# The low part of every fourth weight unit on GpSimd, in a two-block transformer kernel

## Chip, cores and metric

One core of one Trainium2 chip. The metric is the device time of one execution in microseconds. The kernel before takes 3888.52 us (median of two runs, 3886.29 and 3890.76).

## What is computed

Two models in a row on x of 512 tokens by 1024 features, all in float32. The first has two layers; each adds three gated branches (differential attention, latent attention, attention to a memory of 256 tokens) and an MLP with a squared ReLU of 4096 features. The second has one layer: a state-space scan in both directions (SSD), a delta-rule scan (RWKV-7) and a gated recurrence (HGRN-2), each gated and added, then a SwiGLU MLP of 2816 features.

```python
for l in range(2):
    h = rmsnorm(x, g_mix[l])
    dq, dk, dv, c_q, c_kv_kr, xq, gate_logits = split(h @ w_in[l])
    x = x + (gated sum of the three branches) @ w_out[l]
    x = x + relu(rmsnorm(x, g_mlp[l]) @ w_mlp1[l]) ** 2 @ w_mlp2[l]
p = rmsnorm_2(x, norm1_w) @ w_in_2
x = x + (gated sum of SSD, RWKV-7 and HGRN-2) @ w_out_2
h_gate, h_up = split(rmsnorm_2(x, norm2_w) @ ffn_w_in)
x = x + (silu(h_gate) * h_up) @ ffn_w_down
```

## The kernel before, in words

Every large product is made in three passes. A weight w is split into a high part, w rounded to fp32r, and a low part, w minus the high part, also fp32r; the activations are split in the same way, and each tile of the product is high times high, high times low and low times high, accumulated in a PSUM bank (`Tokens`, lines 353 to 355, with the activations as the stationary operand, and `Features`, lines 434 to 436, with the weights as the stationary operand).

`Stream` brings the weights. They come in loads of up to 128 x 2048 values (1 MB), in a ring of three places (`BLOCKS = 3`) in the tile `weights`; a load is one DMA from SP's queue, issued when the last unit of the load three before it has been used. A load is cut into units of up to 128 x 1024, most often two to a load; there are 520 units in the program, numbered in the order of the loads. For each unit ScalarE (ACT) makes the high part with one copy from `weights` to `weights_high` (`Stream.act`, line 289 in the profile), and VectorE (DVE) then makes the low part in place, `weights` minus `weights_high` written back over `weights` as fp32r (`Stream.dve`, lines 295 and 296; the profile shows it as line 296). TensorE waits for the low part of a unit ahead of its first matmul with it, 24 matmuls of 512 columns in a full unit.

The order of everything is written by `Plan`. Each stage is given times on a common scale, whose unit is about a quarter of a weight unit's product; every engine walks the same sorted list of steps and emits its own part of each, so that each engine's queue is in the plan's order and nothing is reordered later. `Tokens` and `Features` are the stages that use the stream. At the first step of unit u they call `stream.act` and `stream.dve` for all units up to u + 3 (`AHEAD = 3`), so ACT and DVE have the parts of a coming unit in their queues between the steps of head norms, attention and scans. An engine that has come to such a part waits there in order: DVE for the high part, ACT for the load.

Beside the products run, at the times that the plan gives them: the head norms (`HeadNorm`, DVE lines 719 to 749), differential attention (DVE lines 1006 to 1026, ACT line 995; it works on two score banks), the state-space scan (DVE lines 2170 to 2223, PE lines 2090 to 2122), the delta rule (PE line 2338) and the gated recurrence.

GpSimd (POOL) has work in one place only. `GatedRecurrence.scores_pool` makes, for each of 14 levels, the differences of cumulated logarithms with two subtractions (lines 2800 and 2801, 128 x 1024 each). ACT takes the exponential of a level (line 2815), DVE scales it (lines 2851 and 2852), PE multiplies it (line 2760), and DVE keeps the masked scores from the banks (line 2863). Level n is begun on POOL when PE is done with level n - 3. In the kernel before, `Block2.pool` calls this function directly, so POOL runs through its levels as fast as its waits let it, outside the plan. The call in `Program.pool` is to the second block alone.

Of the kernel before, what the change touches and what calls it, by code (L numbers as in the profile page):

```python
# [7 lines left out]
F32 = mybir.dt.float32  # L8
# [3 lines left out]
ALU = mybir.AluOpType  # L12
# [9 lines left out]
NT = S // P  # L22
# [34 lines left out]
AHEAD = 3  # L57
# [13 lines left out]
class Lane:  # L71
# [3 lines left out]
    def __init__(self, c, name, engine):  # L75
        self.c, self.name, self.e = c, name, engine
        self.told, self.seen, self.end = {}, {}, None
# [119 lines left out]
class Stage:  # L197


    n = 0  # L200
# [2 lines left out]
        for _ in range(self.n):  # L203
            yield

    pe = act = dve = sp = idle


class Plan:
# [32 lines left out]
class Stream:  # L242
# [4 lines left out]
    def __init__(self, c):  # L247
        self.c = c
        self.loads, self.units, self.issued = [], [], 0
        self.at = {"act": 0, "dve": 0}  # L250

    def features(self, src):

# [31 lines left out]
    def act(self, n):  # L285
        ac, c = self.c.ac, self.c
        for u in range(self.at["act"], min(n, len(self.units))):
            ac.wait_ge("weights", self.units[u][0])
            ac.e.activation(self.part(c.w_high_r, u), self.part(c.w_raw, u), ACT.Copy).then_inc(*ac.tell("high", u))  # L289
            self.at["act"] = u + 1  # L290

    def dve(self, n):
        ve, c = self.c.ve, self.c
        for u in range(self.at["dve"], min(n, len(self.units))):
            ve.wait_ge("high", u)
            ve.e.tensor_tensor(self.part(c.w_raw_r, u), self.part(c.w_raw, u), self.part(c.w_high_r, u).bitcast(F32),  # L296
                               ALU.subtract).then_inc(*ve.tell("low", u))
            self.at["dve"] = u + 1

    def sp(self, u):  # L300

        sp, c = self.c.sp, self.c
        for load in range(self.issued, min(self.units[u][0] + BLOCKS, len(self.loads))):
            src, k, cols, _ = self.loads[load]
            if load >= BLOCKS:
                sp.wait_ge("used", self.loads[load - BLOCKS][3])
            sp.e.dma_start(self.view(c.w_raw, load), src.rearrange("(k p) n -> p k n", p=P)).then_inc(
                *sp.tell(f"weights{load % BLOCKS}", load, by=16))
            c.values[("weights", load)] = c.values[(f"weights{load % BLOCKS}", load)]
            self.issued = load + 1  # L310


class Tokens(Stage):
# [75 lines left out]
    def dve(self):  # L389
        for n, u, t, first, final in self.steps():  # L390
# [3 lines left out]
                self.sink.dve(t, (self.tag, t), self.c.slots[(self.tag, t)][:, 0:self.cols])  # L394
            yield

    def done(self, t=None):
        return [("emptied", self.tag, j) for j in (range(self.tiles) if t is None else (t,))]

# [14 lines left out]
class Features(Stage):  # L414
# [37 lines left out]
    def dve(self):  # L452
        for f, u in self.units:
            for j in range(self.steps):
# [3 lines left out]
                    self.c.stream.dve(u + 1 + AHEAD)  # L458
                yield


    def sp(self):
        for f, u in self.units:
# [306 lines left out]
class SharedKey(Stage):  # L770


    n = 1
# [336 lines left out]
class MergedSplit(Stage):  # L1110


    n = KD
# [113 lines left out]
class Load(Stage):  # L1227


    n = 1  # L1230
# [17 lines left out]
class Tables(Stage):  # L1248


    n = 6
# [52 lines left out]
class Gains(Stage):  # L1304
# [3 lines left out]
    n = 2  # L1308
# [41 lines left out]
class Layer1:  # L1350
# [290 lines left out]
    def dve(self):  # L1641
        self.plan.run(lambda stage: stage.dve())
        self.c.ve.stamp(f"{self.l} end")


class Constants2(Stage):

# [49 lines left out]
    n = 2  # L1697
# [111 lines left out]
class Fetch(Stage):  # L1809


    n = 1
# [164 lines left out]
class ConvolutionEnd(Stage):  # L1977


    n = 1  # L1980
# [564 lines left out]
class DeltaPrep(Stage):  # L2545


    n = 12
# [91 lines left out]
class DeltaNorm(Stage):  # L2640


    n = 12
# [94 lines left out]
class GatedRecurrence(Stage):  # L2738
# [45 lines left out]
            yield  # L2784
        yield

    def scores_pool(self):
        gp = self.c.gp
        gp.wait_ge("cumulated", 1, HH - 1)
        gp.wait_all(self.free)  # L2790
        for n in range(len(self.levels)):
            d, lev, size, e_, late, early = self.level(n)
            cu, e4 = self.cut(self.cum[d], size), self.cut(e_, size)
            at = size - 1 if d == 0 else 0
            ref = cu[:, :, early, at:at + 1].broadcast_to([P, 4 * S // (2 * size), size])
            if n >= 3:
                gp.wait_ge("filled", "level", n - 3, NT - 1)
            else:
                gp.wait_ge("filled", "own", NT - 1)
            gp.e.tensor_tensor(e4[:, :, late, :], cu[:, :, late, :], ref, ALU.subtract).then_inc(*gp.step())  # L2800
            gp.e.tensor_tensor(e4[:, :, early, :], ref, cu[:, :, early, :], ALU.subtract).then_inc(*gp.tell("level_logs", n))

    def scores_act(self):
        ac = self.c.ac
        yield
        for d in range(2):
            ac.wait_ge("forget", d)
            ac.wait_all(self.free)
            ac.e.activation(self.cum[d], self.cum[d], ACT.Ln).then_inc(*ac.tell("log_forget", d))
        yield  # L2810
        yield
        for n in range(len(self.levels)):
            e_ = self.decays[n % 3]
            ac.wait_ge("level_logs", n)
            ac.e.activation(e_, e_, ACT.Exp).then_inc(*ac.tell("level_decay", n))
            yield
        yield
        yield
# [177 lines left out]
class RecurrenceNorm(Stage):  # L2996


    n = 10
# [154 lines left out]
class FirstGates(Stage):  # L3154


    n = 1
# [9 lines left out]
class GateY(Stage):  # L3167


    n = NT  # L3170
# [37 lines left out]
class Block2:  # L3208
# [184 lines left out]
                                      ALU.mult).then_inc(*ve.tell("final", t))  # L3393

    def pool(self):
        self.hgrn.scores_pool()


class Program:
# [35 lines left out]
        self.block2.dve()  # L3435

    def pool(self):
        self.block2.pool()

    def sp(self):  # L3440
# [96 lines left out]
```

## Time and profile before

| what | value |
|---|---|
| median of two runs | 3888.52 us (3886.29 to 3890.76) |
| the profiled execution, its own time | 3889.53 us |
| its span, first to last instruction | 3888.2 us |
| mean granted TensorE clock | 0.956 |
| instructions | 55065 |

The profile shows one execution. "Busy" is the time in which an engine had an instruction under way; matmuls overlap in the pipeline, so their mean durations are longer than their distance. The granted clock is a share of full speed. In the chain that ended last each piece is followed back to what released it; "issue" is time in which the engine waited for nothing that the profile shows, among it the wait for the instruction ahead on the same engine.

### The profile page before, as it was taken

What the parts mean: (1) busy time and instruction counts of PE and PEld (TensorE: products, weight loads), DVE (VectorE), ACT (ScalarE), POOL (GpSimd) and SP (SyncE); (2) the same over time, 40 slices, a digit from 0 to 9 for tenths busy, and PEclk for the clock granted to TensorE, in tenths of its full rate; (3) what the DMA queues carried; (4) which work ended last, traced back from release to release, by engine and by line L of the source; (5) the groups of instructions that cost most, each with busy time, mean ns of one, the idle gap of its engine ahead of it and who ended that gap; (6) DMA issues with size and microseconds to landing.
All of it is one profiled execution on the core that took longest, in us unless ns stands there. A gap on an engine that the chain in (4) does not pass through costs nothing.

```text
span 3888.2 us, 55065 instructions
## 1 busy us (share of the span) xinstructions
PE 3526.3 (91%) x23128; PEld 2901.2 (75%) x23128; DVE 2021.7 (52%) x3605; ACT 1390.1 (36%) x2447; POOL 61.6 (2%) x32
## 2 busy tenths in 40 slices
PE   7879899999989888899899978998899989889997
PEld 6657678788877667688788857776788868768886
DVE  5666653444436656644444356654655568644433
ACT  4345443342224455443333232223322245223221
POOL 0000000000000000000000000000000024000000
PEclk9989999999999999999999988998999999989999
DMA  3211122322232111123233231224110213232232
GB/s 120 65 56 55 33 76 98 98 81 95 96 106 87 62 60 39 49 76 113 82 98 98 98 87 53 82 82 140 38 33 19 95 58 120 92 119 76 98 98 81
DMA packets 260877, 312.16 MB, mean 80 GB/s; under 512 B 45124, under 2 KB 189508, under 8 KB 260632
## 3 DMA queue, kind: packets, MB, share of 16 engines
q1 hardware_dynamic: 258616, 301.70, 24.4%
q10 hardware_dynamic: 2016, 6.95, 0.5%
q8 instruction: 184, 3.01, 0.3%
q14 instruction: 61, 0.50, 0.0%
HBM read 285.03 MB, written 23.59 MB: 79 GB/s over the span
## 4 chain that ended last, share of the span: by engine, by line
PE 48%; DVE 9%; ACT 3%; issue 2%; DMA 1%; SPq 1%; POOL 0%; ACTq 0%; DVEq 0%; POOLq 0%
PE banks L434 8%; PE banks L436 8%; PE banks L435 8%; PE banks L2338 5%; PE banks L353 4%; PE banks L355 4%; PE banks L354 4%; PE banks L2760 1%; PE banks L539 1%; DVE weights_r L296 1%; PE banks L2122 1%; DMA weights<-in_w_in 1%; DVE probabilities L1946 1%; ACT weights_high_r L289 1%; PE banks L2090 1%
## 5 line engine op out<-in xcount | busy, mean ns | idle before, releaser
L296 DVE TENSOR_TENSOR weights_r<-weights,weights_high_r 128x1024 fp32r<-128x1024 f32 (+2 forms) x520 | 602.3, 1163 | 839.3 <-ACT weights_high_r L289 838.1
L434 PE MATMUL banks<-h_T_hi,weights_high_r 128*128 128x512 f32 x1840 | 750.2, 408 | 23.6 <-DVE h_T_lo L567 9.9
L436 PE MATMUL banks<-h_T_hi,weights_r 128*128 128x512 f32 x1840 | 727.2, 395 | 0.0
L435 PE MATMUL banks<-h_T_lo,weights_high_r 128*128 128x512 f32 x1840 | 726.9, 395 | 0.0
L289 ACT ACTIVATE weights_high_r<-weights 128x1024 fp32r<-128x1024 f32 (+2 forms) x520 | 509.8, 991 | 514.7 <-DMA weights<-in_w_mlp 246.2
L434 PEld LDWEIGHTS banks<-h_T_hi,weights_high_r 128*128 128x128 f32 x1840 | 351.8, 191 | 113.6 <-issue 35.2
L436 PEld LDWEIGHTS banks<-h_T_hi,weights_r 128*128 128x128 f32 x1840 | 351.2, 191 | 76.0
L435 PEld LDWEIGHTS banks<-h_T_lo,weights_high_r 128*128 128x128 f32 x1840 | 352.3, 191 | 71.8 <-issue 3.1
L353 PE MATMUL banks<-weights_high_r,h_T_hi 128*128 128x512 f32 (+3 forms) x704 | 294.3, 418 | 20.1 <-DVE weights_r L296 5.0
L355 PE MATMUL banks<-weights_high_r,h_T_lo 128*128 128x512 f32 (+3 forms) x704 | 270.1, 384 | 0.0
L354 PE MATMUL banks<-weights_r,h_T_hi 128*128 128x512 f32 (+3 forms) x704 | 269.3, 383 | 0.0
L353 PE MATMUL banks<-weights_high_r,cellsM_r 128*128 128x512 f32 (+1 forms) x464 | 183.5, 395 | 16.3 <-ACT cellsC L488 13.7
L354 PE MATMUL banks<-weights_r,cellsM_r 128*128 128x512 f32 (+1 forms) x464 | 180.5, 389 | 0.0
L353 PEld LDWEIGHTS banks<-weights_high_r,h_T_hi 128*128 128x128 f32 x704 | 139.8, 199 | 51.8 <-issue 16.4
L355 PE MATMUL banks<-weights_high_r,cellsC_r 128*128 128x512 f32 x432 | 169.6, 393 | 0.0
L354 PEld LDWEIGHTS banks<-weights_r,h_T_hi 128*128 128x128 f32 x704 | 140.1, 199 | 23.1 <-issue 4.2
L355 PEld LDWEIGHTS banks<-weights_high_r,h_T_lo 128*128 128x128 f32 x704 | 139.1, 198 | 23.6
L353 PE MATMUL banks<-weights_high_r,cellsE_r 128*128 128x512 f32 x384 | 150.3, 391 | 3.7 <-DVE cellsS L3131 3.7
L354 PE MATMUL banks<-weights_r,cellsE_r 128*128 128x512 f32 x384 | 150.3, 391 | 0.0
L355 PE MATMUL banks<-weights_high_r,cellsB_r 128*128 128x512 f32 x384 | 149.5, 389 | 0.0
L995 ACT ACTIVATE probabilities<-banks,softmax_stats 128x128 f32<-128x128 f32 (+3 forms) x128 | 66.3, 523 | 175.5 <-DVE softmax_stats L1026 175.5
L353 PEld LDWEIGHTS banks<-weights_high_r,cellsM_r 128*128 128x128 f32 x464 | 88.5, 191 | 37.2 <-issue 16.0
(537 smaller groups left out, 5641.7 us busy)
## 6 DMA issues: line engine op xcount, KB each, us to landing
weights<-in_w_in SPq DMA_DIRECT2D x91, 1024.0 KB, 5.2
weights<-in_w_mlp SPq DMA_DIRECT2D x64, 1024.0 KB, 5.3
weights<-in_ffn_w_in SPq DMA_DIRECT2D x22, 1024.0 KB, 5.1
weights<-in_w_out SPq DMA_DIRECT2D x12, 1024.0 KB, 5.0
weights<-in_ffn_w_down SPq DMA_DIRECT2D x10, 1024.0 KB, 4.9
weights<-in_w_mem_kv SPq DMA_DIRECT2D x8, 1024.0 KB, 5.0
weights<-in_w_diff_o SPq DMA_DIRECT2D x8, 1024.0 KB, 5.2
weights<-in_w_mla_o SPq DMA_DIRECT2D x8, 512.0 KB, 3.4
```

Of the source, the lines that this page charges most:

```text
L289: ac.e.activation(self.part(c.w_high_r, u), self.part(c.w_raw, u), ACT.Copy).then_inc(*ac.tell("high", u))
L296: ve.e.tensor_tensor(self.part(c.w_raw_r, u), self.part(c.w_raw, u), self.part(c.w_high_r, u).bitcast(F32), ALU.subtract).then_inc(*ve.tel ...
L353: pe.e.matmul(out, lhsT=hi[k][:, tok], rhs=wh[:, j, :], start=(k == 0), stop=False)
L354: pe.e.matmul(out, lhsT=hi[k][:, tok], rhs=wl[:, j, :], start=False, stop=False)
L355: mm = pe.e.matmul(out, lhsT=lo[k][:, tok], rhs=wh[:, j, :], start=False, stop=last)
L434: pe.e.matmul(bank[:, :], lhsT=wh[:, k, :], rhs=hi[k], start=(k == 0), stop=False)
L435: pe.e.matmul(bank[:, :], lhsT=wh[:, k, :], rhs=lo[k], start=False, stop=False)
L436: mm = pe.e.matmul(bank[:, :], lhsT=wl[:, k, :], rhs=hi[k], start=False, stop=(k == self.chunks - 1))
L539: mm = pe.e.transpose(bank[0:m, at:at + rows], src, c.ident[0:rows, 0:rows])
L995: ac.e.activation(self.p(n, j)[:, 0:keys], c.slots[(self.tag, f"scores {j}", n)][:, 0:keys], ACT.Exp, bias=st[:, j:j + 1], accum_out=st[:, ...
L1946: ve.e.scalar_tensor_tensor(u, x[:, j:S + j], cw[:, 12 * j + f:12 * j + f + 1], u, ALU.mult, ALU.add).then_inc(*(ve.tell("conv_sum", f) if ...
L2338: mm = pe.e.matmul(bank[h, f * RC:(f + 1) * RC], lhsT=lhsT[h, f, :], rhs=right, start=(n == 0), stop=(n == len(terms) - 1))
```

## The change

The low parts of the units whose number leaves 3 when divided by 4 (130 of 520) are made by GpSimd; VectorE makes the others. `Stream` gets one function, `lows`, that both engines use; each passes over the units that aren't its own. The mark that TensorE waits for is set by whichever engine made the unit. All stages get a `pool` part (idle in most), GpSimd walks the plan in both layers of the first block and in the second, and the level logs of the gated recurrence become steps of the plan there: three steps of waiting, one step for each level, then as many steps as the other engines have.

```diff
-    pe = act = dve = sp = idle
+    pe = act = dve = pool = sp = idle
...
+    def lows(self, lane, name, n, mine):
+        c = self.c
+        for u in range(self.at[name], min(n, len(self.units))):
+            if u % 4 in mine:
+                lane.wait_ge("high", u)
+                lane.e.tensor_tensor(self.part(c.w_raw_r, u), self.part(c.w_raw, u), self.part(c.w_high_r, u).bitcast(F32),
+                                     ALU.subtract).then_inc(*lane.tell(f"low_{name}", u))
+                c.values[("low", u)] = lane.end
+            self.at[name] = u + 1
+
     def dve(self, n):
-        ve, c = self.c.ve, self.c
-        for u in range(self.at["dve"], min(n, len(self.units))):
-            ve.wait_ge("high", u)
-            ve.e.tensor_tensor(self.part(c.w_raw_r, u), self.part(c.w_raw, u), self.part(c.w_high_r, u).bitcast(F32),
-                               ALU.subtract).then_inc(*ve.tell("low", u))
-            self.at["dve"] = u + 1
+        self.lows(self.c.ve, "dve", n, (0, 1, 2))
+
+    def pool(self, n):
+        self.lows(self.c.gp, "pool", n, (3,))
...
# Tokens (Features in the same way, with u + 1 + AHEAD)
+    def pool(self):
+        for n, u, t, first, final in self.steps():
+            if first:
+                self.c.stream.pool(self.ahead(n, u))
+            yield
...
# GatedRecurrence
-    def scores_pool(self):
+    def pool(self):
         gp = self.c.gp
+        for _ in range(3):
+            yield
         gp.wait_ge("cumulated", 1, HH - 1)
...
             gp.e.tensor_tensor(e4[:, :, early, :], ref, cu[:, :, early, :], ALU.subtract).then_inc(*gp.tell("level_logs", n))
+            yield
+        for _ in range(2 + 3 * NT):
+            yield
...
# Block2 (Layer1 gets the same function), and Program.pool calls both layers ahead of the second block
     def pool(self):
-        self.hgrn.scores_pool()
+        self.plan.run(lambda stage: stage.pool())
```

## Rows read from the trace of the kernel before

**Rows 1.** The page: busy time of each engine; the chain that ended last, by engine.
```profile
PE 3526.3 (91%) x23128; PEld 2901.2 (75%) x23128; DVE 2021.7 (52%) x3605; ACT 1390.1 (36%) x2447; POOL 61.6 (2%) x32
...
PE 48%; DVE 9%; ACT 3%; issue 2%; DMA 1%; SPq 1%; POOL 0%; ACTq 0%; DVEq 0%; POOLq 0%
```

**Rows 2.** Windows: busy us (x instructions) of PE, PEld, DVE, ACT, POOL; granted clock; DMA.
```profile
1000.00:1100.00 100.00, 100.00 (x443) 82.87 (x442) 41.02 (x46) 27.50 (x34) 0.00 (x0) 1.00 0.28 95
1500.00:1600.00 100.00, 87.83 (x460) 66.36 (x458) 62.66 (x146) 50.78 (x132) 0.00 (x0) 0.97 0.10 32
```

**Rows 3.** The page: the costliest group, and the DMAs of one weight matrix.
```profile
L296 DVE TENSOR_TENSOR weights_r<-weights,weights_high_r 128x1024 fp32r<-128x1024 f32 (+2 forms) x520 | 602.3, 1163 | 839.3 <-ACT weights_high_r L289 838.1
...
weights<-in_w_mlp SPq DMA_DIRECT2D x64, 1024.0 KB, 5.3
```

**Rows 4.** Line 296 over the whole span: who waited for it (us, times).
```profile
  PEld banks L353: 10.8, 5
  PEld banks L434: 9.9, 4
```

**Rows 5.** Line 296 in the stretches 100:560, 1200:1670 and 2350:3450.
```profile
L296 DVE TENSOR_TENSOR weights_r<-weights,weights_high_r x55: 557/1226/1228, 98.8 to 559.1; 128x1024 fp32r<-128x1024 f32 x43, 128x512 fp32r<-128x512 f32 x8, 128x768 fp32r<-128x768 f32 x2, 128x384 fp32r<-128x384 f32 x2
...
L296 DVE TENSOR_TENSOR weights_r<-weights,weights_high_r x56: 557/1225/1228, 1201.8 to 1668.1; 128x1024 fp32r<-128x1024 f32 x44, 128x512 fp32r<-128x512 f32 x8, 128x768 fp32r<-128x768 f32 x2, 128x384 fp32r<-128x384 f32 x2
...
L296 DVE TENSOR_TENSOR weights_r<-weights,weights_high_r x99: 214/1220/2446, 2350.2 to 3449.5; 128x1024 fp32r<-128x1024 f32 x79, 128x512 fp32r<-128x512 f32 x16, 128x64 fp32r<-128x64 f32 x4
```

**Rows 6.** Timeline of POOL (start us, us taken), stretch 3200:3251.
```profile
3201.44 1.89 POOL L2801 TENSOR_TENSOR cellsC<-cellsE 128x1024 f32<-128x1024 f32 x1
...
3226.53 1.90 POOL L2800 TENSOR_TENSOR cellsC<-cellsE 128x1024 f32<-128x1024 f32 x1 [5.24 <-PE banks L2760]
...
3244.58 3.29 POOL L2800 TENSOR_TENSOR cellsC<-cellsE 128x1024 f32<-128x1024 f32 x1 [5.28 <-PE banks L2760]
3247.83 2.87 POOL L2801 TENSOR_TENSOR cellsC<-cellsE 128x1024 f32<-128x1024 f32 x1
```

**Rows 7.** Timeline of DVE in the same stretch.
```profile
3202.35 2.06 DVE L296 TENSOR_TENSOR weights_r<-weights,weights_high_r 128x1024 fp32r<-128x1024 f32 x1 [2.22 <-ACT weights_high_r L289]
3204.34 1.21 DVE L2851 TENSOR_TENSOR cellsC<-cellsA,cellsC 128x1024 f32<-128x1024 f32 x1
...
3226.48 0.74 DVE L2863 COPY_PREDICATED probabilities<-small,banks 128x512 f32<-128x512 uint32 x1 [0.16 <-PE banks L2760]
...
3245.54 3.41 DVE L2852 TENSOR_TENSOR cellsC<-cellsM,cellsC 128x1024 f32<-128x1024 f32 x1
```

**Rows 8.** The chain that ended last, by line, over the whole span.
```profile
by line: PE banks L434 7.8%; PE banks L436 7.5%; PE banks L435 7.5%; PE banks L2338 5.4%; PE banks L353 4.2%; PE banks L355 4.1%; PE banks L354 4.1%; issue 1.9%; PE banks L2760 1.4%; PE banks L539 1.0%; DVE weights_r L296 0.9%; PE banks L21
```

**Rows 9.** Line 296 in that chain: the first piece, one ACT-bound piece, the last.
```profile
1390.17 0.35 DVE weights_r L296
...
1562.56 0.96 ACT weights_high_r L289
...
1563.54 0.04 DVE weights_r L296
1563.57 1.11 issue
...
3444.15 0.03 DVE weights_r L296
```

**Rows 10.** The same chain, stretch 2451:2454.
```profile
2451.56 1.22 DVE weights_r L296
2452.78 0.61 DVE cellsE L2177
2453.44 1.11 PE banks L2122 x8
```

**Rows 11.** Timeline of PE: the products of one level.
```profile
3213.68 2.50 PE L2760 MATMUL banks<-cellsC 128*128 128x128 f32 x21
```

**Rows 12.** Timeline of DVE: the last instruction of line 296.
```profile
3850.73 1.22 DVE L296 TENSOR_TENSOR weights_r<-weights,weights_high_r 128x1024 fp32r<-128x1024 f32 x1 [6.87 <-ACT weights_high_r L289]
```

More of the change, by code:

```diff
@@ L249, in __init__ @@
         self.loads, self.units, self.issued = [], [], 0
-        self.at = {"act": 0, "dve": 0}
+        self.at = {"act": 0, "dve": 0, "pool": 0}
     def features(self, src):
@@ L458, in dve @@
                     self.c.stream.dve(u + 1 + AHEAD)
+                yield
+    def pool(self):
+        for f, u in self.units:
+            for j in range(self.steps):
+                if j == 0:
+                    self.c.stream.pool(u + 1 + AHEAD)
                 yield
@@ L1643, in dve, with pool @@
         self.c.ve.stamp(f"{self.l} end")
+    def pool(self):
+        self.plan.run(lambda stage: stage.pool())
 class Constants2(Stage):
@@ L2785, in scores_pe, with pool @@
         yield
-    def scores_pool(self):
+    def pool(self):
         gp = self.c.gp
+        for _ in range(3):
+            yield
         gp.wait_ge("cumulated", 1, HH - 1)
@@ L2801, in scores_pool @@
             gp.e.tensor_tensor(e4[:, :, early, :], ref, cu[:, :, early, :], ALU.subtract).then_inc(*gp.tell("level_logs", n))
+            yield
+        for _ in range(2 + 3 * NT):
+            yield
     def scores_act(self):
@@ L3395, in pool @@
     def pool(self):
-        self.hgrn.scores_pool()
+        self.plan.run(lambda stage: stage.pool())
 class Program:
@@ L3437, in pool @@
     def pool(self):
+        for layer in self.layers:
+            layer.pool()
         self.block2.pool()
```

## The prediction

> **What bounds the kernel now.** I read the page first. TensorE (PE) is busy 91% of the span, DVE 52%, ACT 36% and POOL 2%; the chain that ended last is 48% PE and 9% DVE, and it is followed only back to about 1378 us, so its shares are of 65% of the span [rows 1]. Then I cut the span into windows. In the long products PE is at 100% with DVE at 41%; in the attention stretch PE is at 88% and DVE at 63% [rows 2]. So there are two kinds of stretch. In the first, PE is the bound and nothing that DVE sheds can be seen. The second kind is where layer 0 and layer 1 make heads and attention (100 to 560, 1200 to 1670) and where the second block scans (2350 to 3450); there PE waits now and then for short chains through DVE and ACT. The granted clock is 1.00 in the one window and 0.97 in the other, so I put no term of its own on the clock.
>
> **What the weights' low parts cost now.** Line 296 is 520 instructions and 602 us of DVE, mean 1.16 us; DVE stood idle 838 us before them, waiting in its queue for ACT's high part [rows 3]. The products hardly wait for a low part itself: the two largest entries are 10.8 and 9.9 us in all [rows 4]. The cover in the long products: 443 matmuls in 100 us are 0.226 us each, so a unit of 24 takes 5.4 us and a load of two units 10.8 [rows 2]. A load is issued when the third load before it is used up, two loads or 21.7 us ahead of need; less 5.3 us of DMA [rows 3], two high parts of about 1.0 and a low part of 1.2, some 13 us are left. A low part may be several us slower there and PE won't see it.
>
> **What the change moves.** 130 of the 520 instructions go to POOL: 130 x 1.16 = 151 us less DVE, 130 more on POOL. 55, 56 and 99 of the 520 lie in the three sensitive stretches [rows 5], 210 in all, so 52 of the moved ones; the other 78 lie under PE at 100% and cost or bring nothing.
>
> The trace has no POOL instruction on weights. The nearest is the pair at lines 2800 and 2801, also 128x1024 f32, also a subtraction: 1.89 us when it runs alone, up to 3.29 when it meets DVE [rows 6]. I take 1.89 of pure work; the bounds are 1.22 (DVE's own, [rows 10]) and 3.29, and for a form that the trace lacks (fp32r written by POOL) I double 1.89 to 3.8 for the range.
>
> What happens when they meet is to be seen in rows 6 and 7. POOL's line 2801 starts at 3201.44 and is over at 3203.33; DVE's line 296 starts at 3202.35 and takes 2.06 instead of 1.22, which is the rest of POOL's time plus its own. At 3245.54 DVE's line 2852 takes 3.41 beside a POOL instruction that takes 3.29; that is one waiting wholly for the other, in turns. DVE's line 2863, which reads banks, takes its usual 0.74 while POOL is at work at 3226.5 [rows 6, 7]. So a DVE instruction with two inputs in SBUF and a POOL instruction that reads SBUF are serial, and one DVE instruction that reads a bank isn't touched. Where the neighbours are of the first kind, the move replaces 1.22 us by 1.89 in the same queue.
>
> The Trainium skill, Perfetto Trace Analysis, "Optimizing Scalar/DVE Operations", says that the two share an SBUF read port, "so offloading operations between those two might not help". By that rule alone the gain term below would be nought and the sum 27 us higher. The trace bears it out where DVE has both inputs in SBUF, and not at line 2863, which takes 0.74 us beside POOL. The Trainium skill, GPSIMD Engine Reference, "Performance versus the Vector engine", gives 4497 ns for a tensor_tensor of 2048 elements; half of it, an estimate of 2.25 us, would make the two lock terms below 6 us larger. The row has 1.89, and the row is used.
>
> **Gain: what leaves the chain.** Line 296 is 0.9% of 3888 = 35 us of the chain [rows 8]. It has 48 pieces there, from 1390 to 3444 us; 18 of them are stubs, behind which the rest of the instruction stands as "issue" and ahead of which stands ACT's high part, because DVE waits for it in order: 0.96 + 0.04 + 1.11 us [rows 9]. 18 x 2.0 = 36 us more, 71 in all. Layer 0, which the chain doesn't reach, does the same work as layer 1, whose 20 pieces (7 full, 13 stubs) are worth 7 x 1.2 + 13 x 2.1 = 36 us. Of these 107 us a quarter goes: -27 us. If the next chain lies close behind, it is less; the ends are -27 and 0.
>
> **Loss 1: moved units that were on the chain.** 48 + 20 = 68 pieces, a quarter is 17. The next instruction is often of the kind that has to wait: at 2452.78 it is line 2177 with two SBUF inputs, and PE waits for it at 2453.44 [rows 10]; in head norms it is lines 739 to 749. In attention it is small statistics and banks. I take 0.6 as the share: 17 x 0.6 x 1.89 = +19 us. Ends: 0 (POOL always finds DVE at banks) and 17 x 3.29 = 56.
>
> **Loss 2: moved units that were off the chain.** 52 - 17 = 35. DVE is on the chain 9% of 3888 = 350 us, nearly all of it in the sensitive 1390 us after 1378: a chance of 0.25. I take 0.7 as the share of its instructions there that have to wait as lines 296 and 2852 did, a choice between the ends; 35 x 0.25 x 0.7 x 1.89 = +12 us. Ends: 0 and 35 x 0.5 x 1.89 = 33.
>
> **Small terms.** The last unit has number 519, so it is a moved one, and PE waits for it at the end [rows 12]: 1.89 - 1.22 = +0.7. Two or three moved units at the start of a stage are waited for in the same way: +2 in all. POOL now comes to its level logs (lines 2800 and 2801) in the order of the plan, four times behind a low part of its own (units 415, 419, 423, 427). The pair is then up to 1.89 + 2.87 = 4.8 us late. The work hides this: DVE scales a level at 3204.34 and PE takes it at 3213.68, 9.3 less two instructions of 1.2 leaves 6.9 us [rows 7, 11]. I cost it at nothing; with that cover gone it is 4 x 4.8 = 19. ACT and DVE keep their order, SP's queue isn't touched, and nothing is queued on POOL but these logs. All waits added are for a high part that DVE would have waited for.
>
> **The sum.** -27 + 19 + 12 + 2 = +6 us on the profiled execution, 3889.5 us, so 3895.5. The median of the runs shown is 1.0 below that execution: 3894 us. That is no change within 2% (78 us), about what a measurement of this kernel can tell from no change.
>
> **Rivals.**
> *Relief without collision (faster).* POOL's low parts fall where DVE reads banks or idles, as it does 838 us before line 296, so both losses vanish: 3889.5 - 27 + 2 - 1 = 3864. For it: attention works on banks and statistics, 37% of DVE's time there is idle [rows 2]. Against: DVE is busiest just when a high part is ready, since ACT's queue feeds both. Chance 0.22.
>
> *The lock decides (slower).* POOL asks as soon as the high part is ready, in the middle of DVE's chain, and each of the 52 moved units holds that chain for 1.89 us: +98, less 27, +2: 3962; with half of the relief lost too, 3975. It decides from the point at which more than a third of the 52 meet DVE on the chain (27 / 1.89 = 14 pay back the gain, 17 to 20 turn it). For it: both meetings in rows 6 and 7. Against: DVE is on the chain a quarter of the time. Chance 0.08.
>
> *A POOL instruction on weights is much longer than on the logs.* At 3.8 us both losses double: +31, and +4 where PE waits itself: 3929. The 13 us of cover still hide it in the long products. Chance 0.12.
>
> *The order on POOL.* Level logs come late behind low parts and the cover of 6.9 us isn't there, or low parts are held behind the wait for a level: +19 on top, less what no longer collides: about 3905. Chance 0.05.
>
> **How the numbers follow.** The forecast, 3894, with its own range of 3880 to 3910, has a chance of 0.53; the rivals have 0.22, 0.08, 0.12 and 0.05. The range for 8 in 10 goes from 3858, 6 us beyond the first rival for a relief that runs on into the next chain, to 3935, which takes in the long instruction; the lock rival is left out. Faster by over 2% (under 3811) would need more than the whole of line 296 on the chain: 0.01. Slower by over 2% (over 3966) is the upper half of the lock rival: 0.03. Within 2%: 0.96.
>
> **What would show it right or wrong.** In the changed profile the POOL group of line 296's successor should have 130 instructions of 1.9 to 2.6 us mean, some 270 us; under 1.5 or over 3.5 would upset the losses. DVE should have 390 low parts, about 450 us, a few of them and of lines 739 to 749, 1011, 2170 and 2177 stretched to 2 us or more; if none is, the first rival holds. Windows of the long products should stay at PE 100% with the same count of matmuls. Attention (1200 to 1670) should end within 5 us of where it did; more than 15 us later in both layers would be the lock rival. Levels in the second block should stay as far apart as before; more is the POOL order.

## The result, and the profile after

The changed kernel takes 3910.5 us in the median (3897.7 to 3914.7), the kernel before 3888.1 (3883.2 to 3894.0) beside it: a ratio of 1.0053, with a 95% interval of 1.0040 to 1.0065. That is within 2%, and it is 22 us slower, where 6 had been forecast. The profiled execution took 3913.2 us, its span is 3911.9, its granted clock 0.953. (Line numbers behind the change lie higher: 296 is now 297, 353 is 361, 434 is 448, 624 is 644, 1943 and 1946 are 1966 and 1969, 2760 is 2783, 2800 and 2801 are 2825 and 2826.)

The page of the changed kernel has the busy times and the two groups that line 296 has become (busy us, mean ns, idle time ahead of them and its releaser):

```profile
PE 3534.4 (90%) x23128; PEld 2910.7 (74%) x23128; DVE 1971.1 (50%) x3475; ACT 1390.9 (36%) x2447; POOL 364.4 (9%) x162
...
L297 DVE TENSOR_TENSOR weights_r<-weights,weights_high_r 128x1024 fp32r<-128x1024 f32 (+5 forms) x390 | 455.7, 1171 | 753.8 <-ACT weights_high_r L289 753.0
...
L297 POOL TENSOR_TENSOR weights_r<-weights,weights_high_r 128x1024 fp32r<-128x1024 f32 (+2 forms) x130 | 296.9, 2284 | 3487.9 <-ACT weights_high_r L289 3487.9
```

The move was made as the diff says: 130 on POOL, 390 on DVE. But DVE lost only 2021.7 - 1971.1 = 51 us of busy time [rows 1], where 602.3 - 455.7 = 147 us of low parts left it [rows 3]. The other 96 us came back inside DVE's remaining instructions. Matched one by one with those of before, DVE's instructions other than low parts are 88 us longer, 59 of them by more than 0.1 us; in the relief kernel below, where POOL has no low parts, it is one.

The windows of the changed kernel, with the columns of [rows 2]:

```profile
1000.00:1100.00 100.00, 100.00 (x443) 82.89 (x442) 35.84 (x42) 27.86 (x35) 9.76 (x4) 1.00 0.30 100
1500.00:1600.00 100.00, 88.11 (x475) 67.29 (x473) 61.80 (x149) 51.38 (x138) 4.94 (x3) 0.98 0.14 43
```

The long product has the same 443 matmuls in 100 us at PE 100%, with four POOL instructions in it: hidden, as forecast. What the longer instructions are is to be seen in a head norm. The timeline of DVE in the changed kernel (start us, us taken):

```profile
274.80 0.17 DVE L642 TENSOR_TENSOR roots<-roots,small 128x16 f32<-128x16 f32 x1
275.00 2.28 DVE L644 SCALAR_TENSOR_TENSOR small<-roots 128x16 f32<-128x16 f32 x1
277.32 1.03 DVE L759 TENSOR_TENSOR cellsE<-cellsE,small 128x384 f32<-128x384 f32 x2
```

and the timeline of POOL:

```profile
274.87 2.38 POOL L297 TENSOR_TENSOR weights_r<-weights,weights_high_r 128x1024 fp32r<-128x1024 f32 x1 [32.79 <-ACT weights_high_r L289]
```

275.00 + 2.28 = 277.28 and 274.87 + 2.38 = 277.25: an instruction of 16 columns stood for the whole of POOL's. No view of waits has this, since DVE counts as busy; it shows as one instruction longer than its peers. The view of its line gives the shortest, median and longest, in ns; first the kernel before, then the one after:

```profile
L624 DVE SCALAR_TENSOR_TENSOR small<-roots x34: 160/175/193, 16.1 to 1893.6; 128x16 f32<-128x16 f32 x14, 128x4 f32<-128x4 f32 x8, 128x32 f32<-128x32 f32 x8, 128x2 f32<-128x2 f32 x2
```

```profile
L644 DVE SCALAR_TENSOR_TENSOR small<-roots x34: 161/174/2281, 16.0 to 1900.8; 128x16 f32<-128x16 f32 x14, 128x4 f32<-128x4 f32 x8, 128x32 f32<-128x32 f32 x8, 128x2 f32<-128x2 f32 x2
```

The Trainium skill, SBUF — State Buffer, "Who interferes with whom", calls what DVE and GpSimd share "an exclusive lock"; by that rule the two are serial, and the trace agrees, with 2.28 us for an instruction of 0.17. From here on "the lock" is short for this: a DVE instruction stands until POOL's is over.

Not every DVE instruction is held. In the changed kernel 117 DVE instructions other than low parts start well inside a POOL low part (over 0.05 us after its start and over 0.15 before its end). By what they read, and each matched with the same instruction before:

| DVE instruction | started inside | longer by over 0.1 us |
|---|---|---|
| two inputs, both in SBUF (TENSOR_TENSOR, SCALAR_TENSOR_TENSOR, the scan form) | 35 | 35 |
| one input in SBUF: TENSOR_SCALAR, CAST | 8 | 8 |
| one input in SBUF: TENSOR_REDUCE, RECIPROCAL | 10 | 0 |
| an input in the banks, of any kind | 64 | 0 |

So the meeting that [rows 6, 7] show for one instruction of each kind holds throughout: what reads a bank isn't touched. The repeat and the lock kernel and the last kernel below together have 99 of 103, 31 of 31, 0 of 50 and 0 of 208 in these four rows.

### The profile page after: what moved, and what is told of

It reads as the page before. It is cut to its first block, busy times and chain, and to the rows that moved or that the text cites. A ratio compares the mean times of both kernels' runs of the same rounds, so it can differ in the third digit from the quotient of the medians.

```text
span 3911.9 us, 55062 instructions
## 1 busy us (share of the span) xinstructions
PE 3534.4 (90%) x23128; PEld 2910.7 (74%) x23128; DVE 1971.1 (50%) x3475; ACT 1390.9 (36%) x2447; POOL 364.4 (9%) x162
## 4 chain that ended last, share of the span: by engine, by line
PE 66%; DVE 14%; ACT 5%; issue 4%; DMA 2%; SPq 1%; POOL 0%; DVEq 0%; ACTq 0%; POOLq 0%
PE banks L448 10%; PE banks L450 10%; PE banks L449 10%; PE banks L361 7%; PE banks L362 7%; PE banks L363 7%; PE banks L2361 5%; PE banks L559 2%; DMA weights<-in_w_in 2%; ACT weights_high_r L289 1%; DVE weights_r L297 1%; PE banks L889 1%; PE banks L876 1%; ACT probabilities L1015 1%; DVE probabilities L1969 1%
## 5 line engine op out<-in xcount | busy, mean ns | idle before, releaser
L297 DVE TENSOR_TENSOR weights_r<-weights,weights_high_r 128x1024 fp32r<-128x1024 f32 (+5 forms) x390 | 455.7, 1171 | 753.8 <-ACT weights_high_r L289 753.0
L297 POOL TENSOR_TENSOR weights_r<-weights,weights_high_r 128x1024 fp32r<-128x1024 f32 (+2 forms) x130 | 296.9, 2284 | 3487.9 <-ACT weights_high_r L289 3487.9
L1178 DVE TENSOR_TENSOR gate<-gate,banks 128x512 f32<-128x512 f32 x64 | 44.0, 688 | 162.6 <-ACT gate L1170 162.6
```

Source lines behind the costliest of these rows:

```text
L297: lane.e.tensor_tensor(self.part(c.w_raw_r, u), self.part(c.w_raw, u), self.part(c.w_high_r, u).bitcast(F32), ALU.subtract).then_inc(*lane ...
L1178: ve.e.tensor_tensor(y, y, got, ALU.mult).then_inc(*ve.frees(*key))
```

## Experiments

Each kernel was timed in five rounds against the kernel before. The first four repeat the change and put it into one part of the program at a time. All of this kind change one condition in `lows` of the changed kernel; only RANGE differs (and in the very last kernel below the units taken are the odd ones):

```diff
-            if u % 4 in mine:
+            if (u % 4 == 3 and (RANGE)) == (name == "pool"):
```

**The change again.**

> The changed kernel again, for a second trace. If its 22 us are a cost of the program, TensorE's matmuls fall behind those of the kernel before at the same places as in the first trace: some 4 us at 450 to 560, 7 to 9 at 2290 to 2350, 3 at 2787, 3 at 3200 to 3300 net, and the steps of 1.5 to 3 us at the norms (788, 1156, 1908, 2286). Steps that don't come again are chance. Ratio to before 1.0053 within 0.0015.

Measured: 3911.0 against 3889.05, ratio 1.0046 (1.0030 to 1.0062). The loss repeats, and in the same stretches (the table below).

**Heads and attention only**: units 16 to 71 and 184 to 239.

> Only the 28 moved units of the two stretches of heads and attention (units 16 to 71 and 184 to 239) are made by GpSimd, the other 102 by VectorE again. Lock theory (GpSimd holds VectorE's chains): +2 to +8 us on before. Relief theory: 0 to -10. Order theory (level logs come late on GpSimd): only what the plan's order costs by itself, 0 to +6.

Measured: 3885.8, ratio 0.9982 (0.9967 to 0.9998). The loss isn't there; if anything it is a small gain.

**The second block's scans only**: 340 to 451.

> Only the 28 moved units of the second block's convolution and scans (units 340 to 451). Lock theory: most of the 22 us, +12 to +18, with VectorE's tap line stretched from 3.1 to 5.1 us for four at about 2322. Relief theory: below nought.

Measured: 3912.6, ratio 1.0050 (1.0030 to 1.0070). These 28 moved units (of 130) carry the whole loss. By the medians it is +23 us, above the +12 to +18 expected; by the ratio's interval it is +12 to +27, so that excess isn't shown.

**All but these two.**

> Only the 74 moved units in the long products and at their norms. Lock theory: within 2 us of before, since TensorE is at 100% there with 13 us of cover. If it is 5 us or more slower, the steps at the norms (788, 1156, 1908, 2286) are real, and GpSimd costs something where TensorE waits for nothing of it, or the order on GpSimd does.

Measured: 3887.2, ratio 0.9992 (0.9978 to 1.0006). Nothing, as expected.

**Inside the scans**: units 340 to 391, from 2237 to 2718 us in the kernel before, under the state-space branch's convolution and its scan; and 404 to 431, from 3086 to 3307, under the levels of the gated recurrence.

> Only the 13 moved units of the second block's convolution and state-space scan (units 340 to 391). By the traces of the last four runs the scans' loss comes in three places. Lock theory: +10 to +14 us on before here (the convolution's taps and the scan's products have both inputs in SBUF and TensorE waits for them). If the loss is of the levels' order alone, this is within 3 us of before.

> Only the 7 moved units beside the gated recurrence's levels (units 404 to 431). Between 3140 and 3310 us the kernel with the scans' units moved fell 7 to 8 us behind: lock and order together +5 to +9 us on before.

Measured: 3909.4 against 3888.5, ratio 1.0049 (1.0037 to 1.0061), for the first, +21 us and so more than the +10 to +14 expected; 3894.4, ratio 1.0015 (1.0004 to 1.0027), for the second, +6 as expected. The parts add up: +21 and +6 here, -3 for heads and attention, -2 for the rest, together the +22 of the change (8 moved units between 340 and 451 are in none of these four).

What happens in the convolution: DVE takes a feature's taps (line 1969), then multiplies by the gate (1942), PE transposes the result, and the next feature follows. The changed kernel's timeline of DVE:

```profile
2320.82 0.55 DVE L1966 TENSOR_SCALAR probabilities<-probabilities,small 128x512 f32<-128x512 f32 x1 [1.63 <-ACT probabilities L1951]
2321.40 5.12 DVE L1969 SCALAR_TENSOR_TENSOR probabilities<-probabilities,small 128x512 f32<-128x512 f32 x4
2326.44 0.69 DVE L1942 TENSOR_TENSOR gate<-probabilities,gate 128x512 f32<-128x512 f32 x1
2331.05 0.55 DVE L1966 TENSOR_SCALAR probabilities<-probabilities,small 128x512 f32<-128x512 f32 x1 [3.93 <-ACT probabilities L1951]
```

of POOL and of PE:

```profile
2322.81 2.37 POOL L297 TENSOR_TENSOR weights_r<-weights,weights_high_r 128x1024 fp32r<-128x1024 f32 x1 [26.20 <-ACT weights_high_r L289]
```

```profile
2318.11 0.66 PE L559 MATMUL banks<-identity,gate 128*128 128x128 f32 x4 [0.94 <-DVE gate L1942]
...
2327.18 0.66 PE L559 MATMUL banks<-identity,gate 128*128 128x128 f32 x4 [2.93 <-DVE gate L1942]
```

and its windows behind that pause (columns as in [rows 2]; the third figure from the end is the granted clock):

```profile
2328.00:2330.00 2.00, 2.00 (x6) 1.59 (x5) 0.00 (x0) 0.00 (x0) 0.00 (x0) 0.50 0.05 12
2332.00:2334.00 2.00, 2.00 (x10) 1.68 (x9) 1.89 (x4) 0.48 (x1) 0.00 (x0) 1.00 0.00 0
```

The same feature in the kernel before, timeline of DVE:

```profile
2317.11 0.55 DVE L1943 TENSOR_SCALAR probabilities<-probabilities,small 128x512 f32<-128x512 f32 x1 [1.64 <-ACT probabilities L1928]
2317.69 3.12 DVE L1946 SCALAR_TENSOR_TENSOR probabilities<-probabilities,small 128x512 f32<-128x512 f32 x4
...
2321.93 1.22 DVE L296 TENSOR_TENSOR weights_r<-weights,weights_high_r 128x1024 fp32r<-128x1024 f32 x1
2324.18 0.55 DVE L1943 TENSOR_SCALAR probabilities<-probabilities,small 128x512 f32<-128x512 f32 x1 [1.03 <-ACT probabilities L1928]
```

Before, a feature takes 2324.18 - 2317.11 = 7.07 us, with the 1.22 of line 296 in a gap in which DVE would else idle. After, it takes 2331.05 - 2320.82 = 10.23. The taps take 5.12 instead of 3.12: one of them stood behind POOL for 2.0 us. PE's pause grew from 0.94 to 2.93, and behind it the granted clock fell to 0.50, 1.2 in place of 2.4 GHz: six matmuls in 2 us where the window at 1.00 has ten. So 2.0 of the 3.2 us are the lock, and the other 1.2 go with the lower clock: in the kernel before the granted clock is 1.00 throughout this feature.

**The levels' order undone.** The level logs come one step earlier in POOL's plan, ahead of its low part: first with units 404 to 431 only, then with the whole change.

```diff
-            yield
-        for _ in range(2 + 3 * NT):
+            if n:
+                yield
+        for _ in range(3 + 3 * NT):
```

> The same 7 units, but GpSimd has each level's logs one step earlier in its queue, ahead of the low part that stood before it. Order theory (the logs come late behind the low part): 4 us or more of the loss of the run before this one come back, and TensorE's wait for line 2880 (8.3 us between 3200 and 3330) is gone. Lock theory: the loss stays as it is, within 2 us.

> The changed kernel with all 130 units moved, and only the levels' logs one step earlier in GpSimd's queue. Order theory: 6 to 7 us of the 22 come back, +15 on before. Lock theory for the levels: +22 as it was.

Measured: 3887.8, ratio 0.9996 (0.9984 to 1.0007), 6.6 us less than without the edit; and 3902.7, ratio 1.0048 (1.0036 to 1.0060). The timeline of POOL in the changed kernel:

```profile
3203.48 2.36 POOL L297 TENSOR_TENSOR weights_r<-weights,weights_high_r 128x1024 fp32r<-128x1024 f32 x1 [7.25 <-ACT weights_high_r L289]
3205.80 2.82 POOL L2825 TENSOR_TENSOR cellsS<-cellsE 128x1024 f32<-128x1024 f32 x1
3208.59 2.87 POOL L2826 TENSOR_TENSOR cellsS<-cellsE 128x1024 f32<-128x1024 f32 x1
```

POOL stood 7.25 us for ACT's high part with two level logs behind it in its queue, and they start without a wait of their own. With the edit they come first (timeline of POOL, 404 to 431 only):

```profile
3212.92 1.98 POOL L2825 TENSOR_TENSOR cellsS<-cellsE 128x1024 f32<-128x1024 f32 x1 [5.13 <-PE banks L2783]
3214.86 1.89 POOL L2826 TENSOR_TENSOR cellsS<-cellsE 128x1024 f32<-128x1024 f32 x1
3216.71 2.38 POOL L297 TENSOR_TENSOR weights_r<-weights,weights_high_r 128x1024 fp32r<-128x1024 f32 x1
```

PE's waits from 3160 to 3330 in the changed kernel (us in total, times, longest), and below in the kernel with 404 to 431 and the edit:

```profile
PE banks L2783 <- DVE cellsC L2880: 5.0, 3, 2.7
PE banks L2783 <- DVE cellsS L2880: 3.1, 3, 1.4
```

```profile
PE banks L2783 <- DVE cellsC L2881: 2.1, 2, 1.7
```

The kernel with 404 to 431 and without the edit has 4.8 and 3.1 us in the same two rows, and the whole change with the edit has 2.7 in one. So the order theory holds for the levels: some 8 us of waits become 2.1 and 2.7, less but not gone as was expected. In the whole change the time comes down by 6 us against the change's (+16 on before, +15 expected), but the ratio moves by less than its interval, and by time alone that stays open.

**Relief without the lock.** Nobody makes the low part of every fourth unit; its second pass multiplies by the high part once more. PE waits for the high part of these units where it waited for the low one. The output lacks those low parts; the number and form of PE's, ACT's and the DMAs' instructions are unchanged.

```diff
-        return self.part(self.c.w_raw_r, u)
+        return self.part(self.c.w_high_r if u % 4 == 3 else self.c.w_raw_r, u)
...
+            elif u % 4 == 3:
+                c.values[("low", u)] = c.values[("high", u)]
...
-        self.lows(self.c.gp, "pool", n, (3,))
+        self.lows(self.c.gp, "pool", n, ())
```

> Nobody makes the low part of the 130 units: TensorE reads their high part in its place, so the product leaves out the low part of these weights and has the high one twice. VectorE is relieved of 130 instructions and GpSimd holds nothing: the relief alone. My sum had 27 us; with the heads and the long products within 4 us of before, I now expect -5 to -15. Lock theory: the rest up to +22 is what GpSimd's instructions cost.

**The lock without relief.** DVE makes all 520 low parts as before; POOL then subtracts the high part once more from every fourth, so the result lacks it twice, and PE waits for that too.

```diff
-            if u % 4 in mine:
+            if name == "pool" and u % 4 == 3:
+                lane.wait_ge("low", u)
...
+            elif name == "dve":
...
+                if u % 4 == 3:
+                    pe.wait_ge("low again", u)
```

> VectorE makes all 520 low parts as before, and GpSimd then takes the high part off those 130 once more, in the same form (two inputs in SBUF, written over the weights), so their low part is a high part too small; TensorE waits for GpSimd's. Nothing is relieved, everything is held. If relief (-42 us, measured) and lock add up to the changed kernel's +22, this kernel is about 64 us slower than before, at least 45. If it is under 25, relief and lock don't add, and part of the loss comes from elsewhere.

Measured: 3846.6, ratio 0.9887 (0.9873 to 0.9902), so -42 against 3888.5, where -5 to -15 had been expected; and 3959.6, ratio 1.0192 (1.0179 to 1.0205), +73 against 3886.3, near the 64 expected. The first expectation took the small loss in heads and attention for a small relief; by the table below both sides are large there and cancel. The two pages:

```profile
PE 3507.2 (91%) x23128; PEld 2890.9 (75%) x23128; DVE 1882.0 (49%) x3475; ACT 1391.4 (36%) x2447; POOL 60.9 (2%) x32
```

```profile
PE 3543.7 (89%) x23128; PEld 2912.2 (74%) x23128; DVE 2112.1 (53%) x3605; ACT 1390.0 (35%) x2447; POOL 366.2 (9%) x162
```

The relief kernel and the changed one have the same 3475 DVE instructions, so 1971.1 - 1882.0 = 89 us is DVE time spent behind POOL's 130 low parts; with 3605 on both sides, lock alone against before, it is 2112.1 - 2021.7 = 90. That is 0.7 us per low part moved. -42 + 73 = +31 is 9 us above the +22 of the change. They needn't add exactly: POOL's second subtraction comes after DVE's and PE waits for both, and in the relief kernel PE waits for no low part of these units at all. Which of these makes the 9 us was not tried. The lock kernel holds the levels' logs behind POOL's low parts as well, so its +73 is lock and order together.

**More of it where it doesn't hurt.** Every fourth unit outside 340 to 451, then every second one.

> 102 units moved, all but those of the convolution and the scans. The heads alone gave -3.3 us and the long products alone -1.9 (both near noise): if they add, -3 to -6 us on before.

> As the last, but every second unit is GpSimd's (204 units outside the scans). If relief outweighs the lock in heads and attention, about twice the gain, -8 us; if the lock is stronger there where two of GpSimd's instructions come close together, 0 to +10.

Measured: 3887.6, ratio 1.0005 (0.9993 to 1.0018), and 3884.3, ratio 0.9994 (0.9986 to 1.0003). Neither can be told from the kernel before, with 102 and with 204 units moved: the gains of 3 to 6 and of 8 us that were expected aren't there. No version clearly beats it.

The last one shows that the lock's price is one of place. Its page has

```profile
PE 3524.4 (91%) x23128; PEld 2903.1 (75%) x23128; DVE 1883.3 (49%) x3401; ACT 1391.1 (36%) x2447; POOL 527.8 (14%) x236
```

and matched one by one DVE's instructions other than low parts are 77 us longer than before, nearly as much as the change's 88, and the time is the same as before. That relief in heads and attention pays for it is argued from the two kernels above, not tried there.

**Where the time went**, stretch by stretch. The same matmul of the 23128 is found in each trace; the table says by how many us it starts later than in the kernel before. The last row is the part of the end's difference that goes with the clock: half of the time in which PE worked at 0.50, summed (111 us in the kernel before), less that 111. Counted as the union of PE's busy time it is 119, and the row differs by up to 3 us.

```
us in before   change  again  heads  scans  long  conv  levels  relief  lock
         560      3.3    5.4    2.2    5.2   3.3   3.9     4.6   -16.2  23.9
        1200      8.0   10.1    5.8    8.8   4.3   3.6     7.9   -17.2  28.1
        2290     10.8   13.0    8.1    9.2  10.5   9.5    14.7   -19.5  51.3
        2350     17.5   19.7    8.0   14.7  10.5  14.8    14.7   -19.5  52.5
        2700     18.0   21.0    2.8   15.8   0.0  13.7     5.1   -31.6  57.9
        3200     17.1   21.6    1.3   13.4  -1.0  20.5     0.5   -36.7  55.5
        3310     26.3   31.5    1.7   26.2  -0.9  20.8     9.4   -36.3  66.2
        3888     23.7   29.6   -0.5   22.9  -4.3  20.8     5.4   -41.3  71.8
of it clock       +10    +11      0      0    -7    +8      -3     -13   +16
```

Kernels in which nothing was moved in a stretch differ there too, by up to 10 us: single traces, so only what repeats over kernels is read. The clock row has that weakness too, as the second bullet shows. For it there are all runs: the mean granted clock is 0.9570 and 0.9575 in the kernel before (23 runs beside each kernel), 0.9597 in the relief kernel (4 runs) and 0.9510 in the lock kernel (4); in the repeated change it is 0.9534 (10) against 0.9561 (27). One less the clock, times the span, is the time lost to it with PE's idle time included: 155 us against 167, 194 against 165, and 182 against 171. In the trace of before PE works in 119 of 172 such us, so by my estimate -9 us of the relief's time, +20 of the lock's and +8 of the change's go with the clock.

- 2290 to 2350, the convolution: +5 to +7 in the four kernels of the table that have its moved units (change, again, scans, conv), 0 in those without. In the lock kernel, where POOL's part comes after DVE's own, it is +1.2.
- 2350 to 2700, the state-space scan: the trace of before was itself slow here, as the kernels without moved units gain 5 to 11 on it (heads, long, levels). That is its clock: long and levels gain 10 us here and have 10 us less of the clock term. Kernels with moved units here gain 1 at most or lose 1; with the clock term taken out they are 4 to 7 us slower than before (change, again, scans, conv), and long and levels are within 1. So the loss here is some 6. Of the +21 of units 340 to 391 alone these two stretches have some 11; the rest the traces don't place. DVE's line 2200 (2177 before) takes up to 2.86 us in it.
- 3200 to 3310, the levels: +9 to +13 where level units are moved and the logs are late, +0.7 and +1.2 in the two kernels with the logs ahead (not in the table), within 1 where no level unit is moved.
- Relief is earned in heads and attention: -16 in layer 0, 5 of it the clock, and -7 in layer 1 from 1200 to 1700. It is nought from 2290 to 2350, where DVE idles before each feature anyway. Of the 12 from 2350 to 2700, 11 are the slow clock of the trace of before.

## Why the prediction was right or wrong

**Right in sign and class, short in size, and near by luck in part.** The time lies inside the range of 3858 to 3935, and half a microsecond beyond the likeliest case's own, 3880 to 3910. The gain was short by 15 us and the losses by 33 to 42, and these two misses cancel in most. The long products cost nothing; the meetings are serial as read from [rows 6, 7]. Of the signs that the prediction gave, the POOL group came as written (130 of 2.28 us, 297 in all), so did DVE's low parts (390, 456 us) and the stretched instructions; from 1200 to 1700 the same matmuls take 0.8 us less than before, so attention takes what it did. The levels' distance is the sign that came out against the forecast.

**Gain, forecast -27.** Measured by the relief kernel: -42. The clock has 13 of it by the trace, 11 of them by the chance of the trace of before, and 9 by the granted clocks of all runs; without it -29 to -33 is left, about the size of the term. By stretch and without the clock the relief is -11 in layer 0, -7 in layer 1 and -3 from 2290 to 3310, where the forecast had 9 in each of the three. The step "I put no term of its own on the clock" is what failed. That PE's shorter pauses keep the clock up is argued from the convolution, where a longer pause stands ahead of a fall; no run changes a pause alone.

**Losses 1 and 2, forecast +31 together.** Measured: +73 by the lock kernel, and 22 + 42 = 64 by difference. Three things are in these numbers and not in the term.

- The clock: 16 and 23 us by the traces, 20 and 17 by all runs.
- The POOL instruction, which I priced at 1.89: on weights it takes 2.37 for 128x1024, mean 2.28 (the logs of [rows 6] have one input broadcast); 2.37 / 1.89 makes 31 into 39. There the figure of the Trainium skill, GPSIMD Engine Reference, "Performance versus the Vector engine", of which the estimate of 2.25 was made, was nearer than my row.
- The order on POOL, 6 to 9 us, which both kernels have and which stands below.

With the clocks of all runs 73 - 20 - 39 = 14 and 64 - 17 - 39 = 8 are left, less the order 8 to -1: nothing that the runs can tell from nought. So the share that has to wait, taken as 0.6 and 0.7, needs no change. Counted in the changed kernel, 35 of the 51 POOL low parts that start from 100 to 560, 1200 to 1700 and 2350 to 3450 make at least one DVE instruction longer, 0.69. One of its reasons was wrong: the small statistics of attention do wait, as the lock kernel's timelines of POOL and DVE show:

```profile
197.70 2.40 POOL L297 TENSOR_TENSOR weights_r<-weights_r,weights_high_r 128x1024 fp32r<-128x1024 f32 x1 [31.31 <-DVE weights_r L302]
```

```profile
197.54 0.16 DVE L1035 RECIPROCAL softmax_stats<-softmax_stats 128x2 f32<-128x2 f32 x1
197.74 2.38 DVE L1037 SCALAR_TENSOR_TENSOR softmax_stats<-softmax_stats,small 128x1 f32<-128x1 f32 x1
```

An instruction of one column takes 2.38.

**Where it falls.** I spread gain and loss alike over heads, attention and scans. In heads and attention they cancel (0.9982); in the convolution the relief is worth nothing and the meetings cost; units 340 to 451 alone give +23, 340 to 391 alone +21. The last sensitive stretch of the prediction begins at 2350, so the convolution from 2290 on stands in no step of it, and of the state-space branch it had only the scan's line 2177 as an instruction that would wait.

**The order on POOL, costed at nothing.** This step failed in its mechanism. It costs about 6 us: +6 for the level units, and 6.6 back with the logs ahead. The cover of 6.9 us was reckoned against 4.8 us of delay; but POOL first waits for ACT's high part, 7.25 us in the row above, and then makes its low part, so the pair starts 7.25 + 2.36 = 9.6 us late, more than the cover. That all waits added are for a high part that DVE would have waited for was true, but on POOL the logs stand behind such a wait. The rival was real, at a third of the 19 us that it was given.

**The other rivals.** The lock doesn't decide as strongly as forecast for it (3962), since relief pays back two thirds. Relief without collision fell: 59 instructions are longer. The long POOL instruction of 3.8 us fell, at 2.37. The Trainium skill, Perfetto Trace Analysis, "Optimizing Scalar/DVE Operations", by whose rule the prediction put the gain at nought, agrees with the sum (no gain) and not with its parts.

## What to carry to other kernels

Price an offload to GpSimd not by what VectorE sheds but by GpSimd's own duration on every VectorE instruction of the held kinds that it may meet, however small; those that read a bank were never held here. Then ask stretch by stretch whether VectorE's relief is worth anything there. Two kernels that leave work out, one with the relief alone and one with the lock alone, price both sides, where the change alone shows a small difference of two large terms. And a wait put into a nearly idle engine's queue stands ahead of the work behind it: put steps that are ready first, and watch what a longer pause of TensorE does to its clock.

## Unexpected of the hardware

The lock holds very small VectorE instructions for the rest of GpSimd's: 0.17 to 2.28 us for 16 columns, and 2.38 for one column. One-input ones of 32 columns are held as well, from 0.17 to 1.50 us at line 633 and to 2.25 at line 637, while reductions and reciprocals from SBUF (10) and all that read a bank (64) keep their time. The longest of these stands beside POOL's low part of 349.17 us:

```profile
349.34 2.25 DVE L637 TENSOR_SCALAR roots<-roots 128x32 int32<-128x32 int32 x1
```

And a subtraction of 128x1024 on GpSimd takes 2.37 us with two full inputs, 1.89 with one broadcast.
